# Token rows of the first group turned on TensorE instead of loaded; later convolution table; new orders

**Profile.** The page is one execution under the profiler, slowest core; times in us unless marked ns, Lnnn a source line. Parts: engine busy times, 40 slices in busy tenths (PEclk is TensorE's granted clock), DMA queues, the critical chain, the costliest instruction groups (busy, mean ns, idle before and its releaser), DMA issues.

```text
span 490.1 us, 11174 instructions; the slowest of 8 cores (483.5 to 490.1 us)
## 1 busy us (share of the span) xinstructions
PE 462.2 (94%) x3678; PEld 450.4 (92%) x3678; DVE 338.4 (69%) x583; ACT 307.0 (63%) x560; POOL 103.2 (21%) x159
## 2 busy tenths in 40 slices
PE   8689899999999999989899999999999999998991
PEld 8689899999999999979799999999999999998991
DVE  1677599986584389245796888888888866445963
ACT  3688889954665333456776666666666675455773
POOL 2000000002620043200042444444444400000303
PEclk9989899999999999999999999999999999999997
DMA  8996955113715332324804555555555577654002
GB/s 220 286 281 181 308 175 173 44 44 90 225 44 173 105 113 87 109 86 121 280 16 141 174 177 175 177 174 176 173 177 174 173 248 248 193 180 135 2 2 89
DMA packets 22401, 75.32 MB, mean 154 GB/s; under 512 B 2492, under 2 KB 4412, under 8 KB 22216
## 3 DMA queue, kind: packets, MB, share of 16 engines
q1 hardware_dynamic: 22344, 74.61, 48.6%
HBM read 73.16 MB, written 1.44 MB: 152 GB/s over the span
## 4 chain that ended last, share of the span: by engine, by line
PE 54%; issue 13%; ACT 13%; DVE 6%; DMA 6%; POOL 3%; SPq 1%; ACTq 1%; POOLq 0%; DVEq 0%
PE bank L1653 47%; ACT wh L633 5%; DMA wraw<-before_f 3%; POOL hid L598 3%; DMA bx<-before_f 2%; DVE wl L1110 1%; DMA wraw<-weights 1%; ACT opened L1066 1%; DVE p_raw L1608 1%; ACT L622 1%; DVE scaled L1608 1%; DVE bank L1613 1%; ACT ah L875 1%; PE bank L1928 1%; PE bank L1969 1%
## 5 line engine op out<-in xcount | busy, mean ns | idle before, releaser
L1110 DVE TENSOR_TENSOR wl<-wraw,wh 128x1024 fp32r<-128x1024 f32 x104 | 127.0, 1227 | 77.1 <-ACT wh L633 77.1
L1653 PE MATMUL bank<-hh,wh 128*128 128x264 f32 (+2 forms) x576 | 170.2, 295 | 3.8 <-DVE hl L1562 2.4
L1653 PE MATMUL bank<-hh,wl 128*128 128x264 f32 (+2 forms) x576 | 166.7, 289 | 0.0
L1653 PE MATMUL bank<-hl,wh 128*128 128x264 f32 (+2 forms) x576 | 166.3, 289 | 0.0
L633 ACT ACTIVATE wh<-wraw 128x1024 fp32r<-128x1024 f32 x104 | 108.9, 1052 | 23.7 <-PE bank L1653 16.8
L1653 PEld LDWEIGHTS bank<-hh,wh 128*128 128x128 f32 x576 | 108.7, 189 | 8.6 <-issue 6.2
L1653 PEld LDWEIGHTS bank<-hl,wh 128*128 128x128 f32 x576 | 108.8, 189 | 0.3 <-issue 0.2
L1653 PEld LDWEIGHTS bank<-hh,wl 128*128 128x128 f32 x576 | 108.9, 189 | 0.0
L1653 PE MATMUL bank<-hidden_h,wh 128*128 128x262 f32 x176 | 50.2, 285 | 0.7 <-DVE p_raw L1608 0.7
L1653 PE MATMUL bank<-hidden_l,wh 128*128 128x262 f32 x176 | 50.2, 285 | 0.0
L1653 PE MATMUL bank<-hidden_h,wl 128*128 128x262 f32 x176 | 50.1, 285 | 0.0
(11 more groups left out here) (279 smaller groups left out, 940.4 us busy)
## 6 DMA issues: line engine op xcount, KB each, us to landing
wraw<-weights SPq DMA_DIRECT2D x104, 512.0 KB, 4.0
bt<-before_t SPq DMA_DIRECT2D x14, 512.0 KB, 12.7
bx<-before_f SPq DMA_DIRECT2D x12, 512.0 KB, 9.9
xe<-x_ext SPq DMA_DIRECT2D x1, 1560.0 KB, 13.3
y_out<-xe SPq DMA_DIRECT2D x8, 132.0 KB
wraw<-weights SPq DMA_DIRECT2D x4, 256.0 KB, 6.9
wraw<-before_f SPq DMA_DIRECT2D x2, 512.0 KB, 17.0
p_raw<-p_f SPq DMA_DIRECT2D x1, 264.0 KB, 3.6
```

Of the source, the lines that this page charges most:

```text
L1110: nc.vector.tensor_tensor(wl[:, slot(u), :, :], wraw[u % RAWS][:, :, :], wh[:, slot(u), :, :].bitcast(F32), ALU.subtract).then_inc(w_ready, 1)
L1653: last = nc.tensor.matmul(out, a, b, start=start and i == 0, stop=stop and i == 2, skip_group_check=shared)
```

**Timings so far.**

| | us |
|---|---|
| time, median of 3 runs | 493.2 (492.74 to 508.76) |
| the profiled execution's own time | 491.66 |
| its span, slowest core (0) | 490.1 |
| spans of the 8 cores | 483.5 to 490.1 |
| TensorE busy, core 0 | 462.2 (94%) |
| VectorE busy | 338.4 (69%) |
| ScalarE busy | 307.0 (63%) |

**Computes.**

```python
h = _rmsnorm(x, g_mix_pre)
proj = h @ w_in                     # q, k, v, r, glr, u, vs
gate_logit = glr @ w_gla_gate + b_gla_gate
g = log_sigmoid(gate_logit) / 16
b = cumsum(g)
k_dec = k * exp(b_last - b)
S_new = exp(b_last) * S + einsum('nhld,nhle->nhde', k_dec, v)
```

**Change tried.**

- The two token-row tiles of group 0 are no longer loaded. `turn_rows` multiplies the first group's features by the identity on TensorE (16 products of 128 x 128, f32), which puts the rows into banks 0 to 3; squares, rounding and splitting of group 0 read them there. The loads of group 0's later row tiles move up by two buffers.
- `keep_clock` runs 26 products instead of 44.
- Of the constants' table only the first 59 of 323 columns are loaded at the start. The other 264 (convolution) are loaded ahead of unit 5, under a semaphore of their own.
- The orders of loads, of ScalarE's, VectorE's and TensorE's steps in the group phase are new.

The lists of ScalarE and VectorE are cut below; they go on in the same manner to the end of the group phase.

```diff
@@ -290,12 +290,14 @@
         xsq = [t for pair in tap for t in pair]
         f = mixed
 
-        bank = [ctx.enter_context(nc.psum_tensor(f"bank{i}", [P, 512], F32)) for i in range(8)]
+        wide = ctx.enter_context(nc.psum_tensor("wide", [P, 4, 512], F32))
+        bank = [wide[:, i, :] for i in range(4)] + [ctx.enter_context(nc.psum_tensor(f"bank{i}", [P, 512], F32)) for i in range(4, 8)]
+        turned = [wide[:, 2 * i:2 * i + 2, :].rearrange("p a b -> p (a b)") for i in range(TPG)]
         gate_tap, value_tap = [bank[i][:, 0:CT - HALO] for i in (0, 1)], [bank[i][:, 0:CT - HALO] for i in (2, 3)]
         value = [t[:, 0:CT - HALO] for t in tap[1]]
 
 
-        consts_in, gate_in, xe_in, late_in, p_in, stored = (sem(n) for n in ("consts_in", "gate_in", "xe_in", "late_in", "p_in", "stored"))
+        conv_in, consts_in, gate_in, xe_in, late_in, p_in, stored = (sem(n) for n in ("conv_in", "consts_in", "gate_in", "xe_in", "late_in", "p_in", "stored"))
         raw_in, raw_half_in = ([sem(f"{n}{i}") for i in range(m)] for n, m in (("raw_in", RAWS), ("raw_half_in", FIRST)))
         bx_in, bt_in = [sem(f"bx_in{i}") for i in range(5)], [sem(f"bt_in{i}") for i in range(7)]
         made, w_high, w_ready, work_done = (sem(n) for n in ("made", "w_high", "w_ready", "work_done"))
@@ -329,6 +331,8 @@
              "acc_free", "f_copied", "f_squared", "f_summed", "sums_made", "powers", "post_scaled", "x_added", "x_added_pool",
              "post_scaled_pool", "x_squared", "x_summed", "next_sums", "next_powers", "next_high", "next_ready", "p_high", "p_ready"))
         steps, tables_called = sem("steps"), sem("tables_called")
+        rows_turned = sem("rows_turned")
+        rows_of = lambda n: bt[(n - TPG) % 7][:, :] if n >= TPG else turned[n]
         up_scaled, gates_scaled, prefixed, tap0_made, tap1_made, tap2_made, tails_made, gated, hid_made, hid_high, hid_ready, opened_ple, gated_ple = (
             sem(n) for n in ("up_scaled", "gates_scaled", "prefixed", "tap0_made", "tap1_made", "tap2_made", "tails_made", "gated", "hid_made",
                              "hid_high", "hid_ready", "opened_ple", "gated_ple"))
@@ -392,8 +396,11 @@
                 sp.dma_start(wraw[u][:, here, :], weights[u][:, here, :]).then_inc((raw_half_in if h else raw_in)[u], 16)
 
             def load_consts():
-                sp.dma_start(tab[:, :], table).then_inc(consts_in, 16)
+                sp.dma_start(tab[:, 0:T_CB], table[:, 0:T_CB]).then_inc(consts_in, 16)
                 sp.dma_start(low_raw[:, :, :], w_low).then_inc(consts_in, 16)
+
+            def load_conv_table():
+                sp.dma_start(tab[:, T_CB:], table[:, T_CB:]).then_inc(conv_in, 16)
 
             def load_gate():
                 sp.dma_start(gate_w[:, :], w_gate).then_inc(gate_in, 16)
@@ -404,53 +411,54 @@
             def load_before_f(g, j):
                 h = 2 * g + j
                 if h >= 5:
+                    if h == 5:
+                        sp.wait_ge(rows_turned, 2 * TPG)
                     sp.wait_ge(bx_ready, h - 4 if h < 8 else h - 2)
                 sp.dma_start(bx_at[h], before_f[g][:, 4 * j:4 * j + 4, :]).then_inc(bx_in[bx_slots[h]], 16)
 
             def load_before_t(g, i):
                 n = g * TPG + i
-                if n >= 7:
+                if n - TPG >= 7:
                     sp.wait_ge(bt_ready, n - 6)
-                sp.dma_start(bt[n % 7][:, :], before_t[g][:, i, :]).then_inc(bt_in[n % 7], 16)
+                sp.dma_start(bt[(n - TPG) % 7][:, :], before_t[g][:, i, :]).then_inc(bt_in[(n - TPG) % 7], 16)
 
             load_half_unit(0, 0)
+            load_half_unit(1, 0)
+            load_gate()
             load_consts()
-            load_half_unit(1, 0)
-            load_before_t(0, 0)
             load_before_f(0, 0)
+            load_before_f(0, 1)
             load_half_unit(0, 1)
             load_half_unit(1, 1)
-            load_before_f(0, 1)
-            load_before_t(0, 1)
-            load_gate()
             load_before_f(1, 0)
             load_before_f(1, 1)
             load_before_t(1, 0)
+            load_before_f(2, 0)
             load_before_t(1, 1)
-            load_before_f(2, 0)
             load_before_f(2, 1)
             load_before_t(2, 0)
+            load_before_f(3, 0)
             load_before_t(2, 1)
-            load_before_f(3, 0)
-            load_before_f(3, 1)
             load_before_t(3, 0)
             load_before_t(3, 1)
-            load_before_t(4, 0)
+            load_before_f(3, 1)
             load_before_f(4, 0)
             load_before_f(4, 1)
+            load_own()
+            load_before_t(4, 0)
+            load_before_f(5, 0)
             load_unit(2)
-            load_own()
+            load_unit(3)
             load_before_t(4, 1)
-            load_before_f(5, 0)
+            load_before_f(5, 1)
+            load_unit(4)
             load_before_t(5, 0)
-            load_before_f(5, 1)
-            load_unit(3)
+            load_before_f(6, 0)
             load_before_t(5, 1)
-            load_unit(4)
+            load_before_f(6, 1)
+            load_conv_table()
             load_unit(5)
             load_before_t(6, 0)
-            load_before_f(6, 0)
-            load_before_f(6, 1)
             load_before_t(6, 1)
             for u in range(RAWS + FIRST, RAWS + RING):
                 load_unit(u)
@@ -654,10 +662,13 @@
 
             def squares_before(g, i):
                 n = g * TPG + i
-                act.wait_ge(bt_in[n % 7], 16 * (n // 7 + 1))
+                if g:
+                    act.wait_ge(bt_in[(n - TPG) % 7], 16 * ((n - TPG) // 7 + 1))
+                else:
+                    act.wait_ge(rows_turned, TPG + i + 1)
                 if n > 0:
                     act.wait_ge(bt_summed, n)
-                nc.scalar.activation(junk[:, :], bt[n % 7][:, :], ACT.Square, scale=D ** -0.5,
+                nc.scalar.activation(junk[:, :], rows_of(n), ACT.Square, scale=D ** -0.5,
                                      accum_out=b_total[:, n:n + 1]).then_inc(bt_summed, 1)
 
             def powers_before(g):
@@ -672,7 +683,7 @@
 
                 if g >= 1:
                     act.wait_ge(m_made, TPG * (g - 1) + i + 1)
-                nc.scalar.activation(bth[:, i, :], bt[(g * TPG + i) % 7][:, :], ACT.Copy).then_inc(bt_high, 1)
+                nc.scalar.activation(bth[:, i, :], rows_of(g * TPG + i), ACT.Copy).then_inc(bt_high, 1)
 
             def copy_raw(g, i):
 
@@ -735,113 +746,113 @@
                 nc.scalar.activation(xe_h[:, here, :], xe[:, here, :], ACT.Square).then_inc(xe_squared, 1)
 
             act.wait_ge(made, 6)
+            round_gate()
             round_low()
             round_first(0, 0)
+            round_before(0, 0)
+            round_own_low()
+            round_first(1, 0)
+            round_before(0, 1)
             squares_before(0, 0)
-            round_own_low()
-            round_before(0, 0)
-            round_first(1, 0)
+            squares_before(0, 1)
             round_first(0, 1)
+            round_first(1, 1)
+            round_before(1, 0)
+            powers_before(0)
             round_rows(0, 0)
-            round_before(0, 1)
-            round_first(1, 1)
-            squares_before(0, 1)
-            round_gate()
-            powers_before(0)
+            round_before(1, 1)
+            squares_before(1, 0)
+            copy_raw(0, 0)
             round_rows(0, 1)
-            round_before(1, 0)
-            round_before(1, 1)
-            copy_raw(0, 0)
-            squares_before(1, 0)
+            round_before(2, 0)
+            squares_before(1, 1)
             copy_raw(0, 1)
-            squares_before(1, 1)
-            round_before(2, 0)
             powers_before(1)
             magnitudes_before(0)
             round_before(2, 1)
             copy_raw(1, 0)
             soft_logs_before(0)
             squares_before(2, 0)
-            squares_before(2, 1)
-            ends_before(0)
             copy_raw(1, 1)
             round_before(3, 0)
+            ends_before(0)
...
@@ -1234,21 +1246,21 @@
             dve.wait_ge(made, 6)
             gain_first(0)
             split_low_weights()
+            split_before(0, 0)
             split_first(0, 0)
+            split_gate()
+            split_first(1, 0)
             gain_first(1)
-            split_before(0, 0)
-            split_first(1, 0)
+            split_before(0, 1)
             split_first(0, 1)
-            split_before(0, 1)
             split_first(1, 1)
-            split_gate()
-            split_rows(0, 0)
+            split_before(1, 0)
             split_low(0, 0)
-            split_before(1, 0)
             split_low(0, 1)
             split_before(1, 1)
+            split_rows(0, 0)
+            copy_low(0)
             split_rows(0, 1)
-            copy_low(0)
             split_before(2, 0)
             split_low(1, 0)
             split_before(2, 1)
...
@@ -1653,6 +1666,14 @@
```

(154 more changed lines are left out.)

**Estimate beforehand.** TensorE, multiplying nearly all of the span in fixed order, was taken to set the end; 2.5 us back at each of two early stalls gave 493.2 - 5.0 = 488.2 us, range 484.5 to 492.5.

**After the run.** Run time went up by 2.5%.

The changed kernel takes 503.88 us (median of 7 runs, 501.33 to 505.78) against 491.78 us before (7 runs, 490.47 to 508.76): a ratio of 1.025, interval 1.0204 to 1.0296. It is slower, and outside the forecast's range.

A forecast was written before the change was run, and what follows sets the result against it.

The forecast's parts named there:

- What follows keeps its length.: Behind the two stalls in the first 60 us, the rest of the kernel was taken to keep its length.
- The forecast's own way to a slower kernel: ScalarE, in order, lets the first stall grow, the clock stays low longer behind it, the second stall stays: 496 us.
- The stalls on the transfers: TensorE's waits for feature pieces of groups 1 and 4, landing at 24.19 and 50.27 us: 2.5 us back at each.
- the three stretches that the forecast used: TensorE's idleness at 10 to 20, 20 to 30 and 50 to 60 us: 2.30, 3.36 and 1.84 us.
- The sum, 5.0 us: Whole saving expected: 2.5 us at the first stall plus 2.5 us at the second, taken from 493.2 us.
- 493.2 us to start from: The kernel before's time from which the forecast subtracted 5.0 us to get 488.2 us.
- The turning costs TensorE no start: Ahead of TensorE's first keys, 16 turning products add 4.2 us, 18 dropped idle-time products save 4.8: no later start.

The follow-up runs named there:

- real turning with rows of ones: Changed kernel with real turning products, but squares, roundings and differences of group 0's token rows read ones; 489.70 us, ratio 0.9964 against the kernel before.

**Why the prediction was wrong.**

The forecast was 488.2 us with a range of 484.5 to 492.5; 503.88 us were measured. A low core is one whose mean granted clock over the run was under 0.96.

- **"What follows keeps its length."** This step failed. Outside two stalls in the first 60 us the forecast took everything as unchanged, at the clock that it had before. In the measurement of the change two or more cores were low in each of its seven runs; in the profiled one, four cores ran at a granted clock of 0.81 from 20 to 21.5 us up to about 179.5 us. They took 499.5 to 501.3 us and the four at full clock 483.8 to 487.4, with the same program. So **the main cause of the measured 2.5% is the stretch at 0.81**, worth about 15 us on the cores that it hits: they were 10.5 us behind the others at about 120 us, 15.6 us shortly behind the end of the stretch, and 14.6 us at the end. In 60 us they got through 441 matmuls where a core at full clock did 495, so the clock of 0.81 cost about a tenth of the pace. The forecast's own way to a slower kernel, 496 us, had a clock that stays low for longer behind a stall. This one fell while TensorE was busy, 4 to 5 us behind its last gap.
- **Whether the change brings that stretch about.** Not shown. Beside it in that measurement the kernel before had one run in seven as slow (508.76 us). Run again later, on two chips, the changed kernel had low cores in 1 run of 20; the kernel before, on three chips, had them in 4 of 73. Without low cores no difference between the two is shown: 490.39 to 490.69 us, ratio 0.9985 (0.9962 to 1.0007), and 489.54 to 490.14, ratio 0.9988 (0.9963 to 1.0013). With its turning on ones and identity instead of features the changed kernel had low cores in 3 of 29 runs, and the kernel before with an unused turning of real features in 3 of 11. So no part of the change was found that does it. Seven of seven against 1 of 20 is no chance. Which chip the first measurement had isn't recorded, nor whether its kernel before ran on the same one; if it did, the chip alone doesn't explain seven of seven beside one of seven. Whether the chip, its state at that hour, or this kernel on that chip did it can't be told from these runs.
- **The Trainium skill**, on the page TensorE: Matmul & The Clock Gate, in the section Seeing it yourself, describes a limit on peak current that takes a die to 13/16 of the clock once three of its cores run dense matmuls. 13/16 is 0.8125, and the trace agrees with the level, 0.81. It disagrees on who is hit: in the changed kernel's profile cores 2 and 3 stood at 0.81 and cores 0 and 1 of the same die at 1.00. It disagrees on how often: between 60 and 120 us all 8 cores of the kernel before were busy to 59.99 us of 60 or more at a granted clock of 1.00. By that page's rule, which it gives for the default power profile, both kernels would run low in every run; which power profile these chips had isn't recorded.
- **The stalls on the transfers.** The forecast had two stalls of TensorE on feature pieces that came late, and expected them to shrink with 1.2 MB fewer bytes ahead. They did: the gaps of core 0 in the three stretches that the forecast used shrank from 7.50 us to 2.38, its granted clock of 0.83 in two of them went to 1.00, and the waits for pieces that landed at 24.19 and 50.27 us are gone from its chain. Averaged over the cores, TensorE's gaps between 10 and 60 us were 4.7 us before and 2.8 us in the changed kernel's profile in which no core was low. There two cores still have a transfer in their chain: a feature piece that landed at 28.25 us on core 4, a row tile at 60.31 us on core 7. Fewer bytes and the new orders of loads and steps came together and weren't tried apart, so how much each did is open.
- **The sum, 5.0 us.** The mis-sized term. It came from core 0 alone, which reached the products with the own low-rank weights, the first behind the group phase, at 119.7 us while the other seven did at 113.9 to 117.7. Averaged over the cores these products start 3.4 us earlier, 2.1 us of that are left at the end, and of the slowest core's span only 0.5 to 0.7 us in runs without low cores. The kernel's time fell by 0.3 and 0.6 us. That 490.39 and 489.54 us lie in the forecast's range is luck in part: the range is 8 us wide, and the saving was a tenth of the forecast's. Its 493.2 us to start from was a median of three runs, one of them at 508.76; the seven runs have 491.78.
- **The turning costs TensorE no start.** Right in the mean. Its 16 products took 3.77 us on core 0, where 4.2 were expected. Group 0's keys began at 16.05 us on average over the cores before, and at 16.21, 15.57 and 15.63 in the three profiles of the changed kernel; on core 0 at 15.5 before and 16.1 in the first of them.

**What to carry to other kernels.**

On 8 cores, read span and granted clock of each core before any line of an engine: a TensorE that is busy in full can be a slow one, and the number of matmuls in a stretch tells (441 against 495 in 60 us). When cores of one kernel differ by 3% at different clocks, run the same kernel again elsewhere before looking for the cause in the diff. And take what a stall is worth from all cores: here the slowest core of the one profile had the largest gaps of all (7.6 us between 10 and 60 us, against 4.7 on average), and another core takes its place once they are gone.

**What the runs showed of the hardware that was not expected.**

- A third steady level of the granted clock, 0.81, for 158 us on core 2, beside 0.50 and 1.00. It begins while TensorE is busy, 4 to 5 us behind the last gap, and ends at about 179.5 us while TensorE is still busy. Seven of the eight cores had such a gap, of 1.27 to 1.38 us; three of the seven kept 1.00.
- It cost less than its number: 24 products of keys took 3.35 us on core 2 and 3.02 us on core 0 at full clock, 1.11 times, where the clocks stand as 1.23 to 1.
- In the changed kernel's seven runs it hits cores in pairs (2 and 3, 4 and 5, 6 and 7), each pair by itself; two cores of a half of the chip can be low with the other two untouched. Mean clocks below 0.93 came too: 0.83 on cores 0 and 1 beside 0.88 on cores 2 and 3 in one run of real turning with rows of ones (523.96 us), 0.85 on cores 2 and 3 in one of the kernel before (520.69 us).
- A wait of 2.1 to 2.9 us put into TensorE's first keys let the granted clock fall on six of eight cores, and the kernel took 492.15 us, 0.3% more than the kernel before. A wait behind those keys, lengthened from 1.02 to 3.42 us on core 2, made it 494.32 us, 3.9 us more than the changed kernel without it.
